# Hybrid streaming layer on eight cores: chained weight casts, Pool-staged projection weights, the sample's attention moved into the first MLP pass

**Profiler page.** How to read it: one execution, slowest core, us unless ns; L and a number is a source line. 1 busy time by engine, 2 the same in 40 slices (tenths; PEclk the granted TensorE clock), 3 DMA queues, 4 the chain that set the end, 5 groups by cost and what they waited for, 6 DMA issues and landing times.

```text
span 3143.8 us, 74279 instructions; the slowest of 8 cores (3120.0 to 3143.8 us)
## 1 busy us (share of the span) xinstructions
PE 2774.7 (88%) x20388; PEld 1897.7 (60%) x20388; DVE 1446.9 (46%) x2878; ACT 1402.7 (45%) x3543; POOL 352.2 (11%) x750
## 2 busy tenths in 40 slices
PE   1403799999999999999999999999999999999988
PEld 0302367675767576675767666665767666665747
DVE  1512464463636364463636263463636363454601
ACT  1311453536364453537264544536264544536260
POOL 2200011111010111101011101101011101101110
PEclk9856799999999999999999999999999999999999
DMA  6697346546364646546464636556464646445543
GB/s 160 134 112 107 105 113 174 161 106 185 100 192 110 189 97 170 154 110 182 104 187 110 194 100 174 145 124 170 100 193 105 192 100 185 140 132 157 124 154 111
DMA packets 385963, 444.90 MB, mean 142 GB/s; under 512 B 298872, under 2 KB 300400, under 8 KB 384528
## 3 DMA queue, kind: packets, MB, share of 16 engines
q0 software_dynamic: 76160, 285.42, 32.1%
q1 hardware_dynamic: 309392, 154.74, 22.4%
HBM read 352.71 MB, written 52.00 MB: 129 GB/s over the span
## 4 chain that ended last, share of the span: by engine, by line
PE 81%; DVE 5%; SPq 5%; DMA 3%; ACT 3%; issue 3%; POOL 0%; DVEq 0%; ACTq 0%; POOLq 0%
PE p_bank L1102 27%; PE p_bank L1052 27%; PE p_bank L654 15%; PE p_bank L963 6%; SPq L865 4%; PE p_bank L927 2%; PE p_bank L875 2%; DMA s_h1nT<-s_xsb 1%; DVE s_xh L967 1%; DVE s_xsb L616 1%; PE p_bank L696 1%; DMA s_hidT<-win 1%; ACT s_xsb L607 1%; DVE s_tmpy L795 1%; ACT s_xsb L1145 1%
## 5 line engine op out<-in xcount | busy, mean ns | idle before, releaser
L1102 PE MATMUL p_bank<-s_ring,s_hidT 128*128 128x256 bf16 x8192 | 983.6, 277 | 12.1 <-DVE s_xh L1109 11.0
L1052 PE MATMUL p_bank<-s_h1nT,s_ring 128*128 128x512 bf16 x4096 | 928.9, 382 | 33.6 <-DMA s_h1nT<-s_xsb 26.8
L1102 PEld LDWEIGHTS p_bank<-s_ring,s_hidT 128*128 128x128 bf16 x8192 | 806.0, 99 | 162.1 <-issue 20.6
L1052 PEld LDWEIGHTS p_bank<-s_h1nT,s_ring 128*128 128x128 bf16 x4096 | 399.3, 98 | 496.5 <-issue 61.5
L654 PE MATMUL p_bank<-s_xsT,s_WIN 128*128 128x256 bf16 (+2 forms) x4560 | 537.3, 271 | 42.0 <-DMA s_xsT<-s_xsb 15.2
L654 PEld LDWEIGHTS p_bank<-s_xsT,s_WIN 128*128 128x128 bf16 x4560 | 437.3, 99 | 137.8 <-issue 45.5
L1036 ACT ACTIVATE p_bank<-p_bank 128x512 f32<-128x512 f32 x528 | 303.7, 575 | 114.6 <-PE p_bank L1052 92.1
L1037 ACT ACTIVATE s_hidT<-p_bank 128x512 bf16<-128x512 f32 x512 | 305.7, 597 | 47.7 <-ACT p_bank L1036 1.1
L889 ACT ACTIVATE s_Sb<-s_Sb,s_st 128x273 f32<-128x273 f32 (+1 forms) x528 | 268.6, 512 | 67.1 <-DVE s_st L898 43.5
L1023 POOL DMA_DIRECT2D s_ring<-wdn_s x256 | 135.8, 530 | 1032.3 <-PE p_bank L1102 692.8
L612 DVE TENSOR_SCALAR s_xsb<-s_xh,s_stat 128x1024 bf16<-128x1024 f32 (+1 forms) x66 | 49.4, 750 | 417.4 <-ACT s_stat L581 417.4
(11 more groups left out here) (101 smaller groups left out, 1903.4 us busy)
## 6 DMA issues: line engine op xcount, KB each, us to landing
s_ring<-wup_s POOLq DMA_DIRECT2D x256, 512.0 KB, 4.5
s_ring<-wdn_s POOLq DMA_DIRECT2D x256, 512.0 KB, 4.0
s_xh<-xp SPq DMA_DIRECT2D x64, 512.0 KB, 7.6
yp<-s_xh SPq DMA_DIRECT2D x64, 512.0 KB, 5.4
s_hidT<-win SPq DMA_DIRECT2D x12, 768.0 KB, 10.1
wup_s<-wup POOLq DMA_DIRECT2D x16, 512.0 KB, 41.4
wdn_s<-wdn POOLq DMA_DIRECT2D x16, 512.0 KB, 109.1
s_hidT<-wout SPq DMA_DIRECT2D x4, 1024.0 KB, 7.4
```

Source lines behind the costliest of these rows:

```text
L1052: P.add("pe", lambda e: e.matmul(bt[:], lhsT=wt[:, k, (f % 2) * 128:(f % 2) * 128 + 128], rhs=h1nT[:, k, :], start=(k == 0), stop=(k == 7) ...
L1102: P.add("pe", lambda e: e.matmul(o, lhsT=hidT[:, f, 128 * b:128 * b + 128], rhs=wt[:, k, :], start=(f == 0 and b % 2 == 0), stop=(f == 31 ...
```

**Timings so far.**

- time, median of 3 runs: 3147.38 us (3143.87 to 3150.28)
- the profiled execution: 3145.7 us, span of its slowest core 3143.8 us
- PE busy: 2774.7 us, 88% of the span
- PE busy from 180 to 280 us: 0
- first MLP matmul (line 1052): at 361.29 us
- DVE, ACT, POOL busy: 46%, 45%, 11%

**Reference program.**

```python
# prompt: 16 meta tokens + 8192 tokens per stream; sample: 32 tokens per stream, 2 streams per core
def merge(y_conv, y_attn, g_conv, g_attn, w_out):
    return jnp.concatenate([rms_norm(y_conv, g_conv), rms_norm(y_attn, g_attn)], axis=-1) @ w_out
def sq_relu_mlp(x, w_up, w_down):
    h = jax.nn.relu(x @ w_up)
    return (h * h) @ w_down
...
        yc, ya, kw, vw, mk, mv, cs = prompt_mixer(rms_norm(hp, norm_mix[l]), w_in[l], conv_w[l], attn_sinks[l], rel_bias_table)
        hp = hp + merge(yc, ya, norm_conv_out[l], norm_attn_out[l], w_out[l])
        hp = hp + sq_relu_mlp(rms_norm(hp, norm_mlp[l]), w_up[l], w_down[l])
...
        yc, ya, kn, vn, cn = sample_mixer(rms_norm(hs, norm_mix[l]), w_in[l], conv_w[l], attn_sinks[l], rel_bias_table,
                                          cache_k[l], cache_v[l], cache_meta_k[l], cache_meta_v[l], state_conv[l])
        hs = hs + merge(yc, ya, norm_conv_out[l], norm_attn_out[l], w_out[l])
        hs = hs + sq_relu_mlp(rms_norm(hs, norm_mlp[l]), w_up[l], w_down[l])
    y_prompt = rms_norm(hp, norm_final)[:, N_META:]
    y_sample = rms_norm(hs, norm_final)
```

**Patch.** The in- and out-projection weights are issued by Pool instead of SyncE, in half pieces, into six staging slots instead of four, and all of it is emitted ahead of the mixers. The MLP weight casts are chained: each waits for the one before, and the scratch rows are padded so that each row of 4 KB stands alone in DRAM. The sample's mixer leaves the start-up: its in-projection, convolution and attention go into the first MLP pass, ahead of tile 2; its out-projection and norm (`finale`) run in the next-to-last pass. Some Pool copies and memsets go to VectorE.

```diff
     def dma_start(self, out=None, in_=None):
-        self.us = 3.0 + math.prod(out.shape) / 25000.0
+        self.us = 3.0 + min(math.prod(out.shape) / 25000.0, 5.0)
...
-    wsc = [nc.dram_tensor("wup_s", [16, 128, 8, 256], BF16, kind="Internal").ap(),
-           nc.dram_tensor("wdn_s", [16, 128, 8, 256], BF16, kind="Internal").ap()]
+    wsc = [nc.dram_tensor("wup_s", [16, 128, 2064], BF16, kind="Internal").ap()[:, :, 0:2048],
+           nc.dram_tensor("wdn_s", [16, 128, 2064], BF16, kind="Internal").ap()[:, :, 0:2048]]
...
+            slots = [([flat[:, 2048 * i:2048 * i + 1024], flat[:, 2048 * i + 1024:2048 * i + 2048]],
+                      [r_hidT[8 * i], r_hidT[8 * i + 4]]) for i in range(4)]
+            slots += [([ring.t[2 * i + k][:].bitcast(F32) for k in range(2)], ring.r[2 * i:2 * i + 2]) for i in range(2)]
+            sths = []
             for n, (src, dst, rw, g, rg) in enumerate(pieces):
...
-                yield from on("sp", lambda e: e.dma_start(out=stg, in_=src), writes=rs, dma=True, chan=("stg", slot))
...
+                stg, rs = slots[n % 6]
+                while len(sths) >= 6 and S.alive(sths[n - 6]):
+                    yield S.now + 0.1
+                for k in range(2):
+                    yield from on("pool", lambda e: e.dma_start(out=stg[k][:, 0:w], in_=src[:, k, :]), writes=[rs[k]],
+                                  dma=True, chan=("stg", n % 6, k))
+                sths.append(S.spawn(scale(n, dst, rw, g, rg, [stg[k][:, 0:w] for k in range(2)], rs)))
...
         def spill(tl):
-            yield from norm_to_T(tl.xb[0], tl.r_xb[0], 64, gmlp, r_small["gmlp"], h1nT, r_h1nT[0], 0)
...
+            yield from on("sp", lambda e: e.dma_start(out=ysp[:, 0:4], in_=tl.yc[0][:, :, 0:64]), reads=tl.yc[1],
+                          writes=[r_ysp[0]], dma=True)
+            yield from on("sp", lambda e: e.dma_start(out=ysp[:, 4:8], in_=yaT[:, :, 0:64]), reads=r_yaT,
+                          writes=[r_ysp[1]], dma=True)
...
+        def finale():
+            while not all("done" in a for a in tiles[-1].ablk):
+                yield S.now + 0.3
...
+            yield from stage_F(sx, 0)
+            yield from norm_to_T(sx.xb[0], sx.r_xb[0], 64, gmlp, r_small["gmlp"], h1nS, r_h1nS, 0)
...
                     src = (wup_d, wdn_d)[m][i].rearrange("p k c -> p (k c)")
-                    dst = wsc[m][i].rearrange("p k c -> p (k c)")
-                    P.add("pool", lambda e: e.dma_start(out=dst, in_=src), reads=r_WOUT, writes=[r_wsc[m][i]], dma=True)
+                    n = 16 * m + i
+                    pr = [r_wsc[(n - 1) // 16][(n - 1) % 16]] if n else r_WOUT
+                    yield from on("pool", lambda e: e.dma_start(out=wsc[m][i], in_=src), reads=pr, writes=[r_wsc[m][i]],
+                                  dma=True)
+                    ring_state["cast"] = n + 1
...
+        S.spawn(load_mt())
+        S.spawn(feeder(sups[0], None))
+        wth = S.spawn(stage_weights())
         prep_small()
-        S.join(S.spawn(load_x(stl, 0)), S.spawn(load_x(mt, 0)))
+        bth = S.spawn(prep_bias())
+        S.join(wth)
+        prep_late()
         sample_v()
         sample_ctx()
-        S.spawn(stage_A(stl))
-        S.spawn(stage_A(mt))
-        S.spawn(stage_weights())
         sth = S.spawn(sample_prep())
-        bth = S.spawn(prep_bias())
-        prep_late()
         S.spawn(casts())
-        S.spawn(feeder(sups[0], None))
-        run_main([], mix_groups(stl, "q") + mix_groups(mt, "q"))
+        run_main([], mix_groups(mt, "qc"))
...
-        run_main([], mix_groups(stl, "c") + mix_groups(mt, "c"))
-        run_main([], mix_groups(tiles[0], "qc") + mix_groups(tiles[1], "qc"))
+        run_main([], [g for tl in tiles[0:2] for g in mix_groups(tl, "qc")])
...
-            mix = [g for tl in cur.tiles for g in mix_groups(tl, "qc")] if cur is not None else []
+            mix = [g for tl in ([stl] if p == 1 else []) + cur.tiles for g in mix_groups(tl, "qc")] if cur else []
```

More of the change, by code:

```diff
@@ L364, in build @@
     gscr = nc.dram_tensor("gscr", [8, HLEN], BF16, kind="Internal").ap()
-    wsc = [nc.dram_tensor("wup_s", [16, 128, 8, 256], BF16, kind="Internal").ap(),
-           nc.dram_tensor("wdn_s", [16, 128, 8, 256], BF16, kind="Internal").ap()]
+    wsc = [nc.dram_tensor("wup_s", [16, 128, 2064], BF16, kind="Internal").ap()[:, :, 0:2048],
+           nc.dram_tensor("wdn_s", [16, 128, 2064], BF16, kind="Internal").ap()[:, :, 0:2048]]
     gsk = nc.dram_tensor("gsk", [128, 8, HLEN], BF16, kind="Internal").ap()
[L368 to L371, removed]
+    ysp = nc.dram_tensor("ysp", [128, 8, 64], BF16, kind="Internal").ap()
+    r_ysp = [Res("ysp%d" % i) for i in range(2)]
     r_gscr = Res("gscr")
@@ L439, in build @@
         r_kzms = [Res("kzms%d" % a) for a in range(2)]
-        r_xv = r_xh[1][2]
-        xv = xh[1][2][:].bitcast(BF16)
+        gfin = sb("gfin", [128, D], F32)
+        r_xv = Res("g_gfin")
+        xv = gfin[:].bitcast(BF16)
         Vsw = [xv[:, 1024 + 192 * a:1216 + 192 * a] for a in range(2)]
@@ L490, in build @@
         gmlp = sb("gmlp", [128, D], F32)
-        gfin = sb("gfin", [128, D], F32)
+        sstat = sb("sstat", [64, 2], F32)
+        r_sstat = Res("sstat")
         gout = sb("gout", [128, 8], F32)
@@ L496, in build @@
         r_kvst = Res("kvst")
-        r_small = {n: Res("g_" + n) for n in ("table", "gmix", "convw", "gout", "gmlp", "gfin", "t15", "snk")}
+        r_small = {n: Res("g_" + n) for n in ("table", "gmix", "convw", "gout", "gmlp", "t15", "snk")}
+        r_small["gfin"] = r_xv
         out_ops = []
@@ L512, in prep_small @@
             for p in range(2):
-                P.add("pool", lambda e, p=p: e.memset(kz[p][:], 0.0), writes=[r_kzc[p]] + r_kzn[p])
-            P.add("pool", lambda e: e.memset(kzm[:], 0.0), writes=[r_kzm])
-            P.add("pool", lambda e: e.memset(VmT[:], 0.0), writes=r_VmT)
+                P.add("dve", lambda e, p=p: e.memset(kz[p][:], 0.0), writes=[r_kzc[p]] + r_kzn[p])
+            P.add("dve", lambda e: e.memset(kzm[:], 0.0), writes=[r_kzm])
+            P.add("dve", lambda e: e.memset(VmT[:], 0.0), writes=r_VmT)
             for i in range(NRING):
-                P.add("pool", lambda e, i=i: e.memset(Vr[i][:], 0.0), writes=[r_Vr[i]])
+                P.add("dve", lambda e, i=i: e.memset(Vr[i][:], 0.0), writes=[r_Vr[i]])
         def prep_bias():
@@ L550, in stage_weights, with scale @@
                         r_small["gout"]) for q in range(4)]
+            slots = [([flat[:, 2048 * i:2048 * i + 1024], flat[:, 2048 * i + 1024:2048 * i + 2048]],
+                      [r_hidT[8 * i], r_hidT[8 * i + 4]]) for i in range(4)]
+            slots += [([ring.t[2 * i + k][:].bitcast(F32) for k in range(2)], ring.r[2 * i:2 * i + 2]) for i in range(2)]
+            sths = []
             for n, (src, dst, rw, g, rg) in enumerate(pieces):
                 w = src.shape[2]
-                slot = n % 4
-                stg = flat[:, 2048 * slot:2048 * slot + 2 * w].rearrange("p (k c) -> p k c", k=2)
-                rs = r_hidT[8 * slot:8 * slot + 2]
-                yield from on("sp", lambda e: e.dma_start(out=stg, in_=src), writes=rs, dma=True, chan=("stg", slot))
[L557 to L562, removed]
+                stg, rs = slots[n % 6]
[5 more added lines that the diff above has]
+                sths.append(S.spawn(scale(n, dst, rw, g, rg, [stg[k][:, 0:w] for k in range(2)], rs)))
+        def scale(n, dst, rw, g, rg, stg, rs):
+            yield from on("act", lambda e: e.activation(out=dst[:, 0, :], in_=stg[0], func=AF.Copy, scale=g[:, 0:1]),
+                          reads=[rs[0], rg], writes=[rw[0]])
+            yield from on("dve", lambda e: e.tensor_scalar(out=dst[:, 1, :], in0=stg[1], scalar1=g[:, 1:2], scalar2=None,
+                                                           op0=ALU.mult), reads=[rs[1], rg], writes=[rw[1]])
+            while wdone[0] < n:
+                yield S.now + 0.1
+            wdone[0] = n + 1
         def prep_late():
@@ L566, in prep_late @@
                   writes=[r_small["gmlp"]], dma=True)
-            P.add("sp", lambda e: e.dma_start(out=gfin[:], in_=gfin_d.partition_broadcast(128)),
-                  writes=[r_small["gfin"]], dma=True)
             for a in range(2):
@@ L634, in stage_A @@
             for s, (c0, n) in enumerate(tl.subs):
-                yield from norm_to_T(tl.xb[s], tl.r_xb[s], n, None, None, xsT, tl.rx[s], c0, tl.agate)
+                yield from norm_to_T(tl.xb[s], tl.r_xb[s], n, None, None, tl.xT, tl.rx[s], tl.o + c0, tl.agate)
             tl.a_done = True
@@ L695, in v_block @@
             for k in range(8):
-                P.add("pe", lambda e: e.matmul(bt[0:n, off:off + 128], lhsT=xsT[:, k, c0:c0 + n],
+                P.add("pe", lambda e: e.matmul(bt[0:n, off:off + 128], lhsT=tl.xT[:, k, tl.o + c0:tl.o + c0 + n],
                                                rhs=WIN[:, k, COL_V:COL_V + 128], start=(k == 0), stop=(k == 7)),
```

(98 more changed lines are left out.)

16 lines of the change are left out of this document (8 added, 8 removed).

**Effect.** The edit saved 3.7% of the run time.

The changed kernel takes 3034.36 us (median of 4 runs, 3031.09 to 3044.26) against 3148.83 us for the kernel before. The ratio is 0.9631, 95% interval 0.9586 to 0.9677: faster by 3.7%, some 116 us. The profiled execution took 3031.48 us, its slowest core (5) spans 3029.9 us.

What follows compares the result with a forecast made beforehand. The prediction took TensorE as the bound from the first MLP pass on, and the start-up ahead of it. Its terms, 3147 - 143 + 15 + 10 + 12 - 5, gave 3036 us; it predicted 3038, range 2985 to 3095.

Steps and rivals of the forecast that it cites:

- The start-up was to shorten by 143 us: Start-up: with the casts chained, the first MLP matmul comes at about 218 us instead of 361.3, 143 us earlier.
- Block 0's value matmuls: Start-up: staging ends near 90 us, and these matmuls come near 130 us instead of 283.2.
- With one cast in flight the transposes pass between casts: Start-up: SyncE's transposes no longer wait 114.75 us; some 10 us remain for transposes that wait behind a cast.
- Chained casts: MLP weight casts: 7 us each alone, 10 beside ring loads; 32 end near 365 us, just ahead of need.
- 12 us of lag in pass 1: First MLP pass: 12 us added for lag, with the chained casts ending just ahead of need.
- 15 us of matmuls: First MLP pass: the sample's projections and attention add about 15 us to a PE busy 178 of 180 us.
- 10 us of delay: First MLP pass: two more attention blocks in series delay its last norm, adding another 10 us.
- The three terms of pass 1: First MLP pass: 15 us of sample matmuls, 10 us of delayed last norm and 12 us of lag, all added.
- 5 us back: Last pass: it no longer waits for the sample's state at 2995 us; minus 5 us with the new out-projection.
- The strongest way to slower: First pass: chained casts of 15 us last 480 us, pass ends near 580, kernel near 3185; slower overall given 0.04.

**Why the prediction was right, and where its terms were not.**

The prediction was 3038 us, the time 3034.36. The main cause of the gain is the chain of the casts. Issued together, the 32 casts kept the DMA engines full until 276 us. SyncE's queue got one packet of 256 bytes through for each of theirs, 2.3 us for a pair on an engine, so that a transpose issued at 148.4 us landed after 131.1 us and block 0's, held behind it for 114.75 us, only after the casts; from about 180 us on all compute engines stood idle. Two kernels stood in for the pair, the same but for plain copies in place of the transposes; they differ by 128 us. With the chain alone (and the slower emission of casts and loads that it needs) put into the first of them, the time fell by 105 us. With the wait of each cast for the one before taken out of the second, it rose by 103 us, but there the engines stood idle for another reason: a load of the sample's cached keys waited behind the casts in Pool's queue.

Point by point:

- The start-up was to shorten by 143 us. It shortened by 143.7 (first MLP matmul, mean of eight cores, 356.6 to 212.9). Block 0's value matmuls came at 120.4 us on core 5 and not near 130, and from there to the first MLP matmul it took 91 us and not 88. The prediction did not part the gain; the runs do: the chain alone brought the first MLP matmul from 363.8 to 249.7 us (means), and everything else, the staging by Pool, the sample's move and the padding together, from there to 208.6.
- "With one cast in flight the transposes pass between casts" held: 9046 of SyncE's packets to 1372 of Pool's from 140 to 200 us, where it had been 800 to 800. Why they had not passed before was left open by the prediction. It was the turns: one packet of 256 bytes for one of the casts', every other one of which was of 32 KB. The Trainium skill, "DMA: Bandwidth & Descriptors", section "Queues, rings and completion order", states that each DMA engine goes round the queues it has work for, one packet at a time. With that rule the traces agree: 800 to 800, 767 to 767 and 2112 to 2115 in three kernels. Where the page puts a typical packet at some 9 to 17 descriptors, what took turns here was one record of the trace for one, of 256 bytes on SyncE's side.
- Chained casts were put at 7 us alone and 10 beside the ring loads, 32 of them ending near 365 us. They landed in 5.8 us (up) and 7.2 us (down, median), but followed each other every 7.4 and 11.1 us on core 5, whose last was issued at 370.8 (348.6 to 364.5 on the others).
- From that the prediction took 12 us of lag in pass 1. The size was near, the way was not. Hardly any lag of the weights shows: the longest wait for a ring load in pass 1 was 1.4 us on core 7 and 3.9 on core 5, the slowest. With copies in place of the transposes pass 1 of core 7 took 169.4 us with neither casts nor sample in it, 171.1 with the casts alone, 191.2 with the sample alone (the casts had landed before it) and 206.3 with both. So beside the sample the casts cost 15 us; 9.5 of them are a wait for one copy that goes when the casts are gone, and 3.0 are the matmuls themselves, at a granted clock of 0.95 instead of 0.97.
- The sample was to cost 15 us of matmuls and 10 us of delay. It cost 14.6 us of matmuls (11.5 with the casts gone), and 20.6 us of idle PE beside the casts, some 10 with the casts gone. The step that the prediction gave for the delay, two more attention blocks ahead of the pass's last norm, is there: at the end of the pass TensorE waits 5.8 us for that norm's transpose on core 7 (5.7 to 7.0 on all), where it did not wait before. What the prediction missed is at the head of the pass, beside the casts. On core 7 of the changed kernel PE is busy for 28.5 of the 40 us from 240 to 280, and the chain of waits shows the transpose that the next tile needs, which is emitted only after the sample's convolution and takes 18.9 us with the DMA engines full:

```profile
252.84 18.86 DMA s_xsT<-s_xsb
271.95 3.57 PE p_bank L663 x16
```

  With copies in place of the transposes the longest such transfer took 17.0 us beside the casts and 5.2 us when they had landed before the pass, and the idle time of PE in the pass was 23.9 and 11.8 us.
- The three terms of pass 1 came to 37 us, and it grew by 41.0 (mean). That the sum fits is in part luck: the prediction added casts and sample as if each cost its own, for a lag of the weights that did not come, and most of what the casts cost is there only together with the sample.
- From pass 2 on the prediction gave 5 us back, for the last pass that no longer waits for the sample's state. The mean of the cores is 13.0, and it differs by core (1.2 us on core 7, 19.6 on core 5). The last pass gave 4.1 us, of which the wait for the state is the most (5.8 to 1.0 us on core 7), and pass 15, which took over the sample's out-projection, cost 6.8. The prediction has no term for the rest. The 4.2 us of pass 2 come with the sample in pass 1: with the sample left out there, pass 2 took 176.8 us instead of 171.2 (means). The cause of the 11.6 us of passes 3 to 14 stays open. It is not the chain: with the chain alone the passes from the second on took 2609.5 us instead of 2610.1.
- The strongest way to slower was a chained cast of 15 us. The medians stayed at half of that; the longest single cast took 20.2 us (core 2).

What stays open: the padding was not undone alone under the chain, and the staging by Pool was not tried alone. Padding alone brought some 15 us with the casts unchained; with the chain and long packets the start-up had no stall left, so little can hang on it there, but that is argued and not run. The chain was put in together with the slower emission of casts and loads, so these two are priced as one.

**What to carry to other kernels.**

A bulk transfer that nobody waits for yet should be metered when small, urgent transfers share the DMA engines with it: 32 casts issued together cost over 100 us that 32 casts one after another did not, and finished in time all the same. Look at the packets of both queues in the stretch of the stall; equal counts and unequal sizes mean that the small transfer pays one packet of the bulk transfer for each of its own, so either shorten the packets or leave gaps, and the gaps are worth far more (105 us against 15 here). See also which transfer the packets belong to: the one that the engines waited for stood behind another in its own queue. Work moved out of an idle start-up into a pass that TensorE fills costs its matmuls and also what is ordered behind it: 14.6 us of matmuls took 35 us of pass beside the casts, and some 22 us without them. And two additions to one stage can cost more together than apart: the casts cost 2 us of the pass without the sample and 15 with it.

**What the runs showed of the hardware.**

- Two queues with work shared the DMA engines packet for packet, whatever the sizes: 800 to 800, 767 to 767, 2112 to 2115. A pair took 2.3 us where every other cast packet was of 32 KB, and 0.53 us where eight in nine were of 4 KB. The 4-byte packet that closes a transfer took a turn too.
- Plain copies in rows of 256 bytes stalled like the transposes: SyncE was held for 107 us against 115.
- Casts into DRAM rows that adjoin moved in packets of 32 KB (4.7 us each), into rows 32 bytes apart in packets of 4 KB (some 0.5 us each); 32 of them took about 150 us either way.
- Beside chained casts and the sample's transfers, a copy of 256 KB landed after up to 17.0 us; after the casts had gone, in the same pass, none took over 5.2 us.
- A small load issued behind 32 casts in the same queue of Pool waited 138 us. The turns between queues gave it nothing, since it stood in the queue of the casts itself.
